# Expert layers: gate and up matrices in two 8 KB runs per partition, gathered rows turned by four 128 by 128 transposes

**Profile.** The page is one execution under the profiler, slowest core; times in us unless marked ns, Lnnn a source line. Parts: engine busy times, 40 slices in busy tenths (PEclk is TensorE's granted clock), DMA queues, the critical chain, the costliest instruction groups (busy, mean ns, idle before and its releaser), DMA issues. The chain is left out here.

```text
span 3279.6 us, 43695 instructions
## 1 busy us (share of the span) xinstructions
PE 3035.2 (93%) x17007; PEld 2171.7 (66%) x17007; DVE 1156.3 (35%) x1839; ACT 855.7 (26%) x1693; POOL 472.0 (14%) x662
## 2 busy tenths in 40 slices
PE   9988999999999999999898999999779889999995
PEld 7777767777777887887677844444368767444442
DVE  3462664233344333435554500000073465000002
ACT  2423751232223330113462111111121142111111
POOL 0041530000000000000061011111113231111111
PEclk9998999999999999999998999999899999999997
DMA  3342012133323323222002789999843208999996
GB/s 120 101 108 78 2 53 90 40 88 92 102 90 90 99 87 97 97 90 90 15 1 90 284 357 387 431 429 427 330 145 109 65 12 320 378 430 430 429 425 272
DMA packets 240671, 604.79 MB, mean 184 GB/s; under 512 B 39709, under 2 KB 181403, under 8 KB 215324
## 3 DMA queue, kind: packets, MB, share of 16 engines
q1 hardware_dynamic: 228636, 583.05, 47.4%
q0 software_dynamic: 10560, 16.27, 1.3%
q10 hardware_dynamic: 1344, 3.67, 0.5%
HBM read 595.56 MB, written 24.16 MB: 189 GB/s over the span
## 5 line engine op out<-in xcount | busy, mean ns | idle before, releaser
L3009 PE MATMUL bank<-slot,moe_xT 128*64 128x512 f32 x1792 | 434.7, 641 | 59.9 <-DMA slot<-in_moe_w_up 54.7
L3009 PEld LDWEIGHTS bank<-slot,moe_xT 128*64 128x64 f32 x1792 | 152.0, 147 | 301.2 <-issue 286.5
L3123 DVE TENSOR_TENSOR ex_h<-ex_gate,bank 64x512 f32<-64x512 f32 x64 | 44.2, 690 | 863.8 <-ACT ex_gate L3086 863.7
L263 PE MATMUL bank<-hT_hi,cut_lo 128*128 128x512 f32 x1248 | 308.3, 389 | 0.0
L263 PE MATMUL bank<-hT_hi,ahead 128*128 128x512 f32 x624 | 250.7, 402 | 20.9 <-DVEq L471 13.2
L263 PEld LDWEIGHTS bank<-hT_hi,cut_lo 128*128 128x128 f32 x1248 | 234.3, 188 | 48.6
L263 PE MATMUL bank<-hT_lo,ahead 128*128 128x512 f32 x624 | 248.4, 398 | 0.0
L263 PE MATMUL bank<-hT_hi,cut_hi 128*128 128x512 f32 x624 | 244.6, 392 | 3.7 <-DVE cut_hi L292 3.7
L263 PE MATMUL bank<-hT_lo,cut_hi 128*128 128x512 f32 x624 | 243.7, 391 | 0.0
L3037 PE MATMUL bank<-slot,ex_hT 128*64 128x512 f32 x960 | 219.1, 597 | 1.9 <-ACT ex_hT L3090 1.9
L2857 POOL DMA_INDIRECT y_rows<-moe_y,moe_to x68 | 69.9, 1028 | 719.8 <-ACT moe_y L3095 717.5
(11 more groups left out here) (584 smaller groups left out, 5283.1 us busy)
## 6 DMA issues: line engine op xcount, KB each, us to landing
slot<-in_moe_w_down SPq DMA_DIRECT2D x60, 2048.0 KB, 23.7
slot<-in_moe_w_gate SPq DMA_DIRECT2D x58, 2048.0 KB, 16.8
slot<-in_moe_w_up SPq DMA_DIRECT2D x58, 2048.0 KB, 21.5
raw<-in_w_in SPq DMA_DIRECT2D x26, 1024.0 KB, 5.3
raw<-in_w_ffn_in SPq DMA_DIRECT2D x44, 512.0 KB, 5.0
raw<-in_ssd_w_in SPq DMA_DIRECT2D x20, 1024.0 KB, 5.2
raw<-in_attn_w_qkv SPq DMA_DIRECT2D x18, 1024.0 KB, 5.1
raw<-in_w_in SPq DMA_DIRECT2D x24, 512.0 KB, 4.2
```

The source lines that it names most:

```text
L263: last = nc.tensor.matmul(out, a(pa, k), b(pb, k), start=(begins and late == "hi" and k == 0 and n == 0), stop=(ends and late == "lo" and ...
L3009: last = nc.tensor.matmul(GU[s][rows, :], xT[:, s, k * ER:(k + 1) * ER], raw[slot][which][:, k * HID:(k + 1) * HID], start=(k == 0), stop= ...
L3123: nc.vector.tensor_tensor(h[:, s, :], gate[:, s, :], GU[s][right, :], ALU.mult).then_inc(h_ready, 1)
```

**Starting point.**

| what | value |
|---|---|
| median of 3 runs | 3280.04 us (3274.84 to 3282.23) |
| the profiled execution, its span | 3279.6 us |
| TensorE busy | 3035.2 us (93%), 17007 instructions |
| VectorE, ScalarE busy | 1156.3 us (35%), 855.7 us (26%) |
| packets of all DMA | 240671, of them under 8 KB 215324 |
| queue 1 (SyncE's loads) | 228636 packets, 583.05 MB, 47.4% of 16 engines' span |
| queue 0 (GpSimd's gathers and scatters) | 10560 packets, 16.27 MB, 1.3% |
| chain that ended last, wait for a DMA of the up matrix | 7% of the span |
| same chain, turning rows near its end | 2.08 us and 2.10 us, behind the last two-slot load |

**Task.**

```python
def expert_block(args):
    xb, e = args
    h = jax.nn.silu(xb @ w_gate[e]) * (xb @ w_up[e])   # w_gate, w_up: [32, 1024, 512]
    return h @ w_down[e]                               # w_down: [32, 512, 1024]

y_rows = lax.map(expert_block, (x_rows, block_e)).reshape(n_rows, d)
y = jax.ops.segment_sum(y_rows * row_gate[:, None], row_tok, num_segments=t + 1)[:t]
```

**Change tried.** The 1024 rows of a gate or up matrix are split into two halves of 512, and partition p holds rows 4p to 4p+3 of each half, in place of rows 8p to 8p+7. So a partition's 16 KB come from two runs of 8 KB. The gathered rows are turned as four 128 by 128 transposes per block, each of which turns both halves of the tokens' columns; `expert_x` picks the 64 columns that belong to step k. The down matrix and the numbers of bytes and products are as before.

```diff
 def expert_weights(A, layer):
-    return (A.moe_w_gate_2[layer].rearrange("e (p k) m -> e p (k m)", p=P), A.moe_w_up_2[layer].rearrange("e (p k) m -> e p (k m)", p=P),
-            A.moe_w_down_2[layer].rearrange("e (p k) m -> e p (k m)", p=P))
+    by_half = lambda w: w.rearrange("e (h p k) m -> e p h (k m)", h=2, p=P)
+    return by_half(A.moe_w_gate_2[layer]), by_half(A.moe_w_up_2[layer]), A.moe_w_down_2[layer].rearrange("e (p k) m -> e p (k m)", p=P)
+
+def expert_x(xT, s, k):
+    at = k % (KD // 2) * P + k // (KD // 2) * ER
+    return xT[:, s, at:at + ER]
+
+def expert_place(raw, which):
+    return raw if which == DOWN else raw.rearrange("p (h f) -> p h f", h=2)
...
                 def load(e, slot, which, used, times):
                     sp.wait_ge(used, times)
-                    sp.dma_start(raw[slot][which], weights_d[which][ds(e, 1)].rearrange("e p f -> p (e f)")).then_inc(w_loaded[slot][which], 16)
+                    source = weights_d[which][ds(e, 1)].rearrange("e p f -> p (e f)" if which == DOWN else "e p h f -> p (e h) f")
+                    sp.dma_start(expert_place(raw[slot][which], which), source).then_inc(w_loaded[slot][which], 16)
...
                 def turn_x(s, i):
                     pe.wait_ge(x_loaded[s], i * 16)
                     pe.sem_inc(asked, 1)
-                    for k in range(KD):
-                        for rows in (left, right):
-                            last = nc.tensor.matmul(TX[rows, k * ER:(k + 1) * ER], x[rows, s, k:HID:KD], K.ident[rows, rows], start=True, stop=True)
+                    for k in range(KD // 2):
+                        last = nc.tensor.transpose(TX[:, k * P:(k + 1) * P], x[:, s, k:HID:KD // 2], K.ident[:, :])
                     last.then_inc(x_turned, 1)
...
-                            last = nc.tensor.matmul(GU[s][rows, :], xT[:, s, k * ER:(k + 1) * ER], raw[slot][which][:, k * HID:(k + 1) * HID],
+                            last = nc.tensor.matmul(GU[s][rows, :], expert_x(xT, s, k), raw[slot][which][:, k * HID:(k + 1) * HID],
                                                     start=(k == 0), stop=(k == KD - 1))
```

More of the change, by code:

```diff
@@ L2577, in load @@
         for which in matrices:
-            sp.dma_start(self.raw[slot][which], self.weights[which][e]).then_inc(self.loaded[slot][which], 16)
+            sp.dma_start(expert_place(self.raw[slot][which], which), self.weights[which][e]).then_inc(self.loaded[slot][which], 16)
 def moe(nc, K, A, layer, tail):
@@ L2683, in turn @@
                 def turn(e):
-                    for k in range(KD):
-                        for half, rows in halves:
-                            last = nc.tensor.matmul(turned_bank[e][rows, k * ER:(k + 1) * ER], token_rows[rows, e, k:HID:KD], K.ident[rows, rows],
-                                                    start=True, stop=True)
+                    for k in range(KD // 2):
+                        last = nc.tensor.transpose(turned_bank[e][:, k * P:(k + 1) * P], token_rows[:, e, k:HID:KD // 2], K.ident[:, :])
                     return last
@@ L2717, in _ @@
                     for which, (half, rows) in zip((GATE, UP), halves):
-                        last = nc.tensor.matmul(K.bank[0][rows, :], xT[:, 0, k * ER:(k + 1) * ER], raw[0][which][:, k * HID:(k + 1) * HID],
+                        last = nc.tensor.matmul(K.bank[0][rows, :], expert_x(xT, 0, k), raw[0][which][:, k * HID:(k + 1) * HID],
                                                 start=(k == 0), stop=(k == KD - 1))
@@ L2934, in _ @@
                         words = slice(steps[0] * HID, (steps[-1] + 1) * HID)
-                        sp.dma_start(raw[1][which][:, words], weights_d[which][ds(e, 1)].rearrange("e p f -> p (e f)")[:, words]).then_inc(
+                        sp.dma_start(raw[1][which][:, words], weights_d[which][ds(e, 1)].rearrange("e p h f -> p (e h) f")[:, part, :]).then_inc(
                             w_loaded[1 + part][which], 16)
@@ L3019, in last_gate_up @@
                             for which, rows in ((GATE, left), (UP, right)):
-                                last = nc.tensor.matmul(GU[1][rows, :], xT[:, 1, k * ER:(k + 1) * ER], raw[1][which][:, k * HID:(k + 1) * HID],
+                                last = nc.tensor.matmul(GU[1][rows, :], expert_x(xT, 1, k), raw[1][which][:, k * HID:(k + 1) * HID],
                                                         start=(k == 0), stop=(k == KD - 1))
```

**Outcome.** Change in run time: -0.75%.

The changed kernel takes 3255.75 us (median of 4 runs, 3254.23 to 3257.27) beside 3281.14 us for the kernel before on the same chip (median of 4 runs, 3274.84 to 3297.70): ratio 0.9925, 95% interval 0.9905 to 0.9945, so about 25 us or 0.75% faster, with 18 to 31 us inside the interval. The profiled execution's span went from 3279.6 to 3252.4 us.

A forecast was written before the change was run, and what follows sets the result against it. TensorE was taken to bound the expert stage's first 120 us or so, then the DMA. From 3280 us, 20 us gained (10 per layer) and 7 us lost to packets gave 3267 us, range 3251 to 3284.

The forecast's parts named there:

- the shorter turning: Turning a block's rows: four transposes take 0.6 us, not 2.10, saving 1.5 us per block; 20 us in all.
- Two bounds, one after the other: Expert stage: TensorE sets the pace for the first 120 us or so, then the full DMA; TensorE's savings there become waiting.
- Idle DMA time that is filled: First eight or so blocks of a layer: slots freed up to 10 us earlier fill idle DMA time, 6 us per layer.
- Turnings outside that stretch: Two turnings behind the last load, 2.5 us, and one in routing, 1.5 us, per layer.
- The cost of 16,000 more packets: Loads in the DMA-bound stretch: 1,000 more packets per engine, at half of 14 ns each, lose 7 us.
- The prediction's strongest rival: 8 KB packets slow the full stretches 3%, losing 21 us over about 700 us: about 3288 us; slower by over 0.2%: 0.16.

**Why the prediction was right, and which of its terms were off.**

The prediction was 3267 us, 3251 to 3284, with faster as the likeliest; measured were 3255.75 us. Direction, mechanism and range held, but the gain is about 25 us and not 13 us. The forecast was 20 us gained by the shorter turning less 7 us lost to packets. Measured were about 21 us for the turning, and a few us gained, not 7 us lost, by the rest of the change. A beat here is the time from the start of one block's gate and up products to the next one's.

**Two bounds, one after the other: right.** The claim was that TensorE leads the first part of each expert stage and the DMA the rest, so that a shorter turning pays only at first. With the turning made 1.1 us longer again in the loop over blocks 8 and on, 22 of 33 turnings of a layer, the kernel took 3254.05 us, the same as without. With only seven turnings per layer lengthened at the start it took 3259.43 us, and with all of them 3265.70 us.

**The main cause is the shorter turning.** The 16 products became four transposes, and a turning went from 2.10 to 0.69 us on the chain (forecast: 0.6 us). With the turning padded to its old length and the new 8 KB loads kept, the kernel took 3273.37 us, ratio to the kernel before 0.9988; the change had 0.9925. That is about 21 of the 25 us, and the interval of 0.9978 to 0.9997 leaves 1 to 7 us for the rest of the change. The padding stands in for the old 16 products: no run kept these beside the new loads.

**Idle DMA time that is filled, put at 6 us per layer: near, and somewhat too large.** From block 1 to block 30 the two layers became 7.3 and 4.6 us shorter, with all that the packets cost and bring already in it. The turning's own share shows beside the kernel with the padded turning, which has the same loads: from there to the changed kernel these blocks became 4.4 and 4.5 us shorter. TensorE's beats fell from 13.3 to 11.9 us, and the DMA was full from block 9 on, not from block 11.

**Turnings outside that stretch, put at 4 us per layer: too small.** Three of them were counted per layer (and the 2.5 us for two of them was less than twice the 1.5 us that the prediction gave to one), but there are four: two in the routing stage, one between blocks 30 and 31, and the one behind block 31 whose result nobody uses. Four times 1.4 us is 5.6 us per layer, and the stretches that hold them became shorter by 8.0 and 5.7 us. In the first layer 1.6 us of that are block 30's gate and up products, which took 8.45 and not 10.07 us, and that is not the turning.

**The cost of 16,000 more packets, put at 7 us: the term that failed most.** It came from an upper bound of 14 ns per packet, spread over all stages and halved. Within the full stretches the beat rose by 0.055 and 0.115 us in the two layers for 16 more packets per engine, 3.4 and 7.2 ns each, 5.3 ns in the mean; over 20 beats of each layer that is 3.4 us. These differences are small: among the kernels with 8 KB runs the second layer's mean beat lies between 15.56 and 15.65 us. With 2 KB runs in one layer, six times the extra packets, it is 5.1 ns each. What the prediction left out is that shorter packets also give something back. The median time of a gather from issue to landing fell from 8.7 to 7.2 us, and with the padded turning it was 7.0 us, so the new loads bring this and not the shorter turning. With 16 KB runs again in the second layer alone it was 8.7 us there and 7.0 us in the first, and TensorE waited 2.8 us for gathers in the second layer's first blocks. That kernel took 3255.95 us, ratio 0.9934, where half of the 7 us should have come back: in that layer cost and return cancel to within what can be measured.

**The prediction's strongest rival.** It gave 3288 us by adding 21 us for slower full stretches to the forecast of 3267 us, in which 7 us for the packets were already counted; with 21 in place of 7 it is 3281 us. Neither came: the full stretch of the second layer moves 425 GB/s with 8 KB runs and 429 with 16 KB, 1% and not 3%.

**The open rest.** With the turning at its old length the kernel is still 3 to 4 us faster than before. In the profiled executions the first 11 beats of layer 1 are 3.9 us shorter, those of layer 2 1.2 us. In the kernel before two of them are 14.5 and 14.6 us, the first with a wait of 1.15 us for a gather, the second with a gate and up group of 8.43 us, not 7.09 us, at a granted clock of 0.85. With the padded turning and 8 KB runs neither occurs. So the gathers are the likely source, but no run changed the gathers alone. The lengthened turnings were also 0.07 us short of the old ones per block.

**What to carry to other kernels.**

Divide a pipelined stage by who leads the beat before pricing a saving. A saving of the compute engine counts in the blocks ahead of the point where the DMA becomes full, and only up to the idle DMA time there, and once more in every block for which nothing is loaded any more; count those blocks one by one, fill and drain too. Price a packet from the full stretch, where the bytes per beat are constant, and not from the queue's total, which holds the small packets of all other stages.

**What the runs showed of the hardware.**

Where the DMA is full, an extra packet costs about 5 ns with the bytes unchanged (3.4 and 7.2 ns from 16 to 8 KB, 5.1 ns from 8 to 2 KB): 429 GB/s with 16 KB runs for gate and up, 425 with 8 KB, 411 with 2 KB, in the same 250 us of the second layer.

Gathers on another queue land sooner beside shorter runs. Their median in a layer is 8.6 to 8.9 us with 16 KB runs for gate and up, 6.9 to 7.3 us with 8 KB and 6.3 us with 2 KB. The Trainium skill, DMA: Bandwidth & Descriptors, section Queues, rings and completion order, says that an engine takes turns between its queues packet by packet. If longer runs make longer packets in its sense too, a gather waits longer for each turn; the medians go that way, and no trace here shows the turns themselves.

For the same 64 tokens' rows, 16 products of 64 by 64 took 2.10 us, 0.13 us each, and four transposes of 128 by 128 0.69 us, 0.17 us each. Five products of 128 by 128 against the identity, the padding of one run, took 1.31 us, 0.26 us each and two records each.

A short wait came with a second cost behind it, twice. In the kernel before, first layer (the timeline, then a window: length, busy time of TensorE, its weight loads, VectorE, ScalarE and GpSimd, granted clock, DMA share, GB/s):

```profile
1940.19 2.15 PE L3000 MATMUL bank<-ident,moe_x 64*64 64x64 f32 x32 [1.15 <-DMA moe_x<-x_rows,ex_col]
1942.27 0.74 PE L3028 MATMUL bank<-ident,ex_h 64*128 64x64 f32 x4
1943.03 8.43 PE L3009 MATMUL bank<-slot,moe_xT 128*64 128x512 f32 x32
```

```profile
1943.00:1952.00 9.00, 8.99 (x37) 2.95 (x38) 0.00 (x0) 0.88 (x2) 1.02 (x2) 0.85 1.01 429
```

After 1.15 us of waiting for a gather, the granted clock of the next 9 us is 0.85, which mixes stretches at 2.4 and 1.2 GHz, and the products take 8.43 us and not 7.09. With 16 KB runs in the second layer the same followed a wait of 1.58 us: 8.55 us at 0.83. In the changed kernel the same block of that layer had no such wait and took 7.09 us. In the kernel before, 1.15 us of waiting thus came with 2.5 us more over two beats. That the wait caused the lower clock is suggested by the order of things in both places and was not tested. In the run with 16 KB in the second layer a wait of 0.65 us, and one of 0.62 us with another of 0.73 us right behind it, had gate and up groups of 7.09 us behind them.
